# A DeltaNet head's rounds: both pieces of the next head's projection at one place, ahead of the transposes

## The chip, the cores and the metric

The kernel runs on all 8 cores of one Trainium2 chip, each core on its own 128 of the 1024 output tokens, with no traffic between cores. The metric is device time in microseconds of the slowest core; the median of several executions is compared.

## The reference

One decoder layer in float32: a token mixer of two branches, then cross-attention, then a feed-forward block. The change lies in the first branch, a chunked gated DeltaNet with 8 heads of 128, over 16 chunks of 64 tokens. For each chunk a unit lower triangular matrix is inverted, as a product of powers:

```python
def unit_lower_inverse(n):
    t = jnp.eye(C) + n
    p = n
    for _ in range(int(math.log2(C)) - 1):
        p = p @ p
        t = t + t @ p
    return t
...
k, v, q = silu(causal_conv(x @ w_in))        # l2-normalised k and q
n = -(k * beta) @ k.T * decay                # strictly lower, per chunk
t = unit_lower_inverse(n)
# then a scan over the chunks: state <- g * state + k_dec.T @ (u - w @ state)
```

## The kernel before, in words

Each core works out the branch for a frame of 1024 positions that ends with its own tokens, head by head; `pe_step`, `act_step`, `dve_step` and `pool_step` are the instruction streams of one head `g` on TensorE (PE), ScalarE (ACT), VectorE (DVE) and GpSimd (POOL). The engines run their own streams in order and meet at semaphores, so on PE the order is what is written out by hand.

Three strands are woven into one head step on PE:

- **The factor** of head `g`. Sixteen 64x64 blocks lie as eight tiles with two blocks each on their diagonal. After a preparation (lines 788 to 837) come six rounds `r` (lines 840 to 883). A round has two groups `j` of four tiles. PE multiplies the power by itself and by the sum so far (lines 858, 860 and 863, into the PSUM tiles DA and DB). ACT copies the new power out of PSUM (line 1048, `pT_copied`, one copy for each group), DVE adds to the sum (line 1156). In the first five rounds PE then turns four tiles of the power (the transposes of line 873, into DC, `p_turned`), and ACT (line 1053, for group 0) and DVE (line 940, for group 1) spread them into `p_full`, the stationary operand of the next round's products.
- **The chain** of head `g - 1`, a scan over its tiles: `pe_link` issues one link in each of four slots of a round: after either group of products, right after the transposes, and at the round's end. A link waits for a small ACT or DVE instruction that the link before it released (lines 567, 587, 595). The first head step has no chain, since there is no head before it.
- **The projection** of head `g + 1`: 40 pieces, of three matmuls each (`three`, lines 232 to 234: a float32 product out of a high and a low part), 512 columns wide for the 32 pieces of k and v, 260 for the 8 of q. `share()` issues the pieces of the next stretch of `CUTS`, a hand-written list with one stretch for each of 18 places. Stretches 5 to 14 belong to the first five rounds, two a round: the first place is after both groups of products and their links, **ahead of the wait for `pT_copied` and the transposes**; the second is **behind the transposes and the third link, ahead of the fourth link and the next round's products**. In the before version a round has one piece at either place; the fifth round has one and three, all four of q. The last head step (`g` = 7) has no next head; it fills its places from another list, `EARLY_CUTS`.

The round's core, as PE meets it:

```python
last.then_inc(s.dd_done, 1)                   # products of group j
pe_link(k, pe, chain_bank, g - 1, slot(r, j))
...
share()                                       # first place
if r == 5:
    continue
pe.wait_ge(s.pT_copied, 10 * g + 2 * r + 2)
...                                           # four transposes
last.then_inc(s.p_turned, 1)
pe_link(k, pe, chain_bank, g - 1, slot(r, 2))
share()                                       # second place
pe_link(k, pe, chain_bank, g - 1, slot(r, 3))
```

Of the kernel before, what the change touches and what calls it, by code (L numbers as in the profile page):

```python
# [622 lines left out]
def deltanet(nc, k, a):  # L623
    with ExitStack() as ctx:
# [110 lines left out]

        PIECES = 5 * KT

        CUTS = (0, 4, 6, 12, 18, 24, 25, 26, 27, 28, 29, 30, 31, 32, 33, 36, 37, 38, PIECES)

        V0_COPIED, V1_COPIED = 1, 3  # L740

        def pieces(pe, h, i0, i1):


            for i in range(i0, i1):
                n, f, m = (i // (2 * KT), i // KT % 2, i % KT)
                w = use(h, n, f)
                if m == 0:
                    if f == 0:
                        pe.wait_ge(k.w_split, unit(h, n) + 1)  # L750
                    wait_read(pe, w - 2)
                if n == Q:
                    out = bank(w)[:, 0:2 * Q_N].rearrange("p (s n) -> p s n", s=2)
                    last = turned_unit(k, pe, unit(h, n), out, k.xh, k.xl, lambda x, m: q_places(x[:, m, :]), m, m + 1)
                else:
                    last = turned_unit(k, pe, unit(h, n), bank(w), k.xh, k.xl,
                                       lambda x, m: x[:, m, f * HALF:(f + 1) * HALF], m, m + 1)
                if m == KT - 1:
                    last.then_inc(s.half_done if f == 0 and n != Q else k.w_used, 1)
# [17 lines left out]
        def pe_step(pe, g):  # L777
            h, b = g + 1, g % 2
            cut = iter(range(len(CUTS) - 1))

            def share():
                i = next(cut)
                if h == HEADS:
                    early(pe, EARLY_CUTS[i], EARLY_CUTS[i + 1])
                else:
                    pieces(pe, h, CUTS[i], CUTS[i + 1])
            share()
# [1404 lines left out]
def hybrid_layer(nc, a, weights, out):  # L2192
    k = Names()
    k.weights = weights
    with ExitStack() as ctx:
# [29 lines left out]
        with ExitStack() as dn:  # L2225
            def sbd(name, shape, dt=F32):
                return dn.enter_context(nc.sbuf_tensor(name, shape, dt))
            k.neg_strict = sbd("neg_strict", [P, P])
            k.ident_2 = sbd("ident_2", [P, CHUNK])
            k.beta, k.lnb, k.gam, k.gtot, k.gl = (sbd(n, [P, HEADS, TT]) for n in ("beta", "lnb", "gam", "gtot", "gl"))  # L2230
            k.cw = sbd("cw", [P, CONV * 3 * HEADS])
            k.own_place = sbd("own_place", [P, OWN_CHUNKS, P])
            k.own_mask = sbd("own_mask", [P, OWN_CHUNKS, P])
            k.xpad = [sbd(f"xpad{i}", [P, CONV - 1 + SEQ]) for i in range(2)]
            k.kT = [sbd(f"kT{i}", [P, SEQ]) for i in range(2)]
            setup(nc, k, a)
            k.PP = pp.enter_context(nc.psum_tensor("PP", [P, 1024], F32))
            k.DC = pp.enter_context(nc.psum_tensor("DC", [P, 1024], F32))
            deltanet(nc, k, a)
# [106 lines left out]
```

## Time and profile before

| | us |
|---|---|
| median of 3 runs | 927.74 |
| the runs | 927.74, 926.13, 1003.88 |
| the profiled execution, its time | 926.71 |
| its span on core 0, the slowest | 925.3 |
| spans of the eight cores | 910.7 to 925.3 |
| first head step with rounds (core 0) | from about 60 to 104 |
| six head steps with chain and projection | from about 104 to 447, some 57 each |

The times of the profile are microseconds from the span's start on core 0, unless another core is named. One row of a timeline is one instruction, or several of one kind in a row (x8). A float32 matmul shows as two records, so that four products are x8. Matmuls overlap in the array: a row's duration is that of one matmul through the array, and what one costs the engine is the distance from its start to the next one's.

### The profile page before, as it was taken

The page shows a single profiled execution, that of the slowest core. Times are in us where ns is not written, and L with a number is a line of the kernel's source. Part 1 is how long each engine was busy: PE and PEld are TensorE (multiplying, and loading weights), DVE is VectorE, ACT ScalarE, POOL GpSimd, SP SyncE. Part 2 cuts the span into 40 slices and gives each one's busy share as a digit, 9 for nine tenths or more (in the row PEclk, how much of TensorE's full clock was granted, in tenths as well). Part 3 has the DMA queues.
Part 4 walks back from the last instruction along what each step waited for, and adds up shares of the span by engine and source line. Part 5 has one row for each costly group of instructions (what it writes and reads, how often), then busy time and mean ns, then how long its engine had stood idle before and what let it go on. Part 6 is the DMA issues. An engine that isn't in the chain of part 4 may idle for free.

```text
span 925.3 us, 16167 instructions; the slowest of 8 cores (910.7 to 925.3 us)
## 1 busy us (share of the span) xinstructions
PE 873.0 (94%) x5072; PEld 740.6 (80%) x5072; DVE 624.2 (67%) x987; ACT 506.1 (55%) x910; POOL 48.3 (5%) x63
## 2 busy tenths in 40 slices
PE   5999999999999999999898999998999999799996
PEld 4887888888888888888677889986777797588885
DVE  4466675856758567585755837768867974778776
ACT  5255454555455554555545355549676865657573
POOL 0020020200102001020100000000000000000000
PEclk9999999999999999999999999999999999878887
DMA  8400100100010000101111337556678996599990
GB/s 252 162 35 12 36 23 24 47 24 25 24 46 25 24 24 24 46 24 47 48 46 52 108 99 249 182 160 208 222 231 264 338 335 224 159 278 323 326 323 24
DMA packets 34113, 118.47 MB, mean 128 GB/s; under 512 B 4208, under 2 KB 5616, under 8 KB 34032
## 3 DMA queue, kind: packets, MB, share of 16 engines
q1 hardware_dynamic: 33024, 113.78, 38.1%
q0 software_dynamic: 1008, 3.67, 1.5%
q8 instruction: 44, 0.72, 0.3%
q14 instruction: 37, 0.30, 0.1%
HBM read 116.91 MB, written 0.52 MB: 127 GB/s over the span
## 4 chain that ended last, share of the span: by engine, by line
PE 83%; DVE 6%; ACT 4%; issue 4%; DMA 3%; ACTq 0%; DVEq 0%; SPq 0%
PE PP L232 7%; PE PP L234 7%; PE PP L233 7%; PE PP L253 5%; PE PP L255 5%; PE PP L254 5%; PE DA L860 3%; DMA raw<-in_weights 3%; PE DB L860 2%; PE ai_p L233 2%; PE ai_p L234 2%; PE ai_p L232 2%; PE DC L873 2%; PE DA L803 2%; DVE wlo L227 2%
## 5 line engine op out<-in xcount | busy, mean ns | idle before, releaser
L227 DVE TENSOR_TENSOR wlo<-raw,whi 128x1024 fp32r<-128x1024 f32 x115 | 141.0, 1245 | 55.3 <-ACT whi L222 53.7
L232 PE MATMUL PP<-xh,whi 128*128 128x512 f32 (+2 forms) x320 | 125.8, 393 | 2.1 <-ACTq L1214 1.4
L222 ACT ACTIVATE whi<-raw 128x1024 fp32r<-128x1024 f32 x115 | 118.6, 1052 | 14.9 <-DMA raw<-in_weights 10.8
L234 PE MATMUL PP<-xh,wlo 128*128 128x512 f32 (+2 forms) x320 | 115.7, 362 | 0.0
L233 PE MATMUL PP<-xl,whi 128*128 128x512 f32 (+2 forms) x320 | 115.3, 360 | 0.0
L253 PE MATMUL PP<-whi,xh 128*128 128x512 f32 x166 | 70.7, 426 | 4.9 <-DVE wlo L227 3.6
L234 PEld LDWEIGHTS PP<-xh,wlo 128*128 128x128 f32 x320 | 60.2, 188 | 9.8
L255 PE MATMUL PP<-whi,xl 128*128 128x512 f32 x166 | 67.7, 408 | 0.0
L232 PEld LDWEIGHTS PP<-xh,whi 128*128 128x128 f32 x320 | 60.6, 189 | 8.7 <-issue 2.4
L254 PE MATMUL PP<-wlo,xh 128*128 128x512 f32 x166 | 67.5, 407 | 0.0
L233 PEld LDWEIGHTS PP<-xl,whi 128*128 128x128 f32 x320 | 60.7, 190 | 6.0
L1053 ACT ACTIVATE dn_p_full<-DC 64x256 f32<-64x256 f32 x80 | 30.2, 378 | 42.3 <-PE DC L873 41.8
L227 DVE TENSOR_TENSOR xl<-raw,xh 128x1024 fp32r<-128x1024 f32 x38 | 45.2, 1221 | 6.6 <-ACT xh L222 5.6
L253 PEld LDWEIGHTS PP<-whi,xh 128*128 128x128 f32 x166 | 33.0, 199 | 13.2 <-issue 7.3
L253 PE MATMUL PP<-xh 128*128 128x512 f32 x90 | 39.7, 441 | 2.4 <-DVE xl L227 1.7
L222 ACT ACTIVATE xh<-raw 128x1024 fp32r<-128x1024 f32 x38 | 38.7, 1049 | 5.5 <-DMA raw<-in_weights 3.0
L595 DVE SCALAR_TENSOR_TENSOR K<-K,gtot_e,DA 128x128 f32<-128x128 f32 x42 | 14.6, 348 | 38.8 <-PE DA L546 38.8
L940 DVE COPY dn_p_full<-DC 64x256 f32<-64x256 f32 x80 | 34.1, 426 | 8.3 <-PE DC L873 7.1
L255 PEld LDWEIGHTS PP<-whi,xl 128*128 128x128 f32 x166 | 32.8, 198 | 7.4
L860 PE MATMUL DA<-dn_pd,dn_p_full 128*128 128x128 f32 x256 | 36.1, 284 | 2.3 <-ACT dn_p_full L1053 2.3
L254 PEld LDWEIGHTS PP<-wlo,xh 128*128 128x128 f32 x166 | 33.0, 199 | 6.2 <-issue 0.2
L255 PE MATMUL PP<-xh,xl 128*128 128x512 f32 x90 | 37.2, 414 | 0.0
(411 smaller groups left out, 2052.0 us busy)
## 6 DMA issues: line engine op xcount, KB each, us to landing
raw<-in_weights SPq DMA_DIRECT2D x153, 512.0 KB, 5.3
pr<-in_weights SPq DMA_DIRECT2D x20, 512.0 KB, 8.6
oa<-in_weights SPq DMA_DIRECT2D x10, 512.0 KB, 7.5
qT<-in_weights SPq DMA_DIRECT2D x10, 512.0 KB, 8.2
ga<-in_weights SPq DMA_DIRECT2D x10, 512.0 KB, 8.7
xn<-in_x_frame SPq DMA_DIRECT2D x8, 512.0 KB, 12.1
turned_p<-in_ln_g POOLq DMA_DIRECT2D x3, 512.0 KB, 5.5
turned_p<-in_ln_b POOLq DMA_DIRECT2D x3, 512.0 KB, 7.9
```

The costliest lines, as they stand in the source:

```text
L222: act.activation(split_part(k, u, 0), tiles(k.raw[raw_slot(u)]), ACT.Copy).then_inc(k.w_rounded, 1)
L227: dve.tensor_tensor(split_part(k, u, 1), tiles(k.raw[raw_slot(u)]), split_part(k, u, 0).bitcast(F32), ALU.subtract).then_inc(k.w_split, 1)
L232: pe.matmul(out, w_hi, x_hi, start=first, stop=False)
L233: pe.matmul(out, w_hi, x_lo, start=False, stop=False)
L234: return pe.matmul(out, w_lo, x_hi, start=False, stop=last)
L253: pe.matmul(out, h, hi[:, c, :], start=first and i == 0, stop=False)
L254: pe.matmul(out, h, lo[:, c, :], start=False, stop=False)
L255: done = pe.matmul(out, l, hi[:, c, :], start=False, stop=last and i == 1)
L803: last = pe.matmul(ch(DA, c), ch(kT[b], c), ch(kT[b], c), start=True, stop=True)
L860: last = pe.matmul(tiles(out, CHUNK), p_full[:, c, :], pd[:, :, i, j, :], start=True, stop=True)
L940: last = copy(diag(p_full, e, j), turned[:, :, BLOCKS[e]])
L1053: spread_p(lambda out, src: act.activation(out, src, ACT.Copy), 0)
```

## The change

The list of cuts is changed, nothing else. In each of the first four rounds the piece of the second place goes to the first, which then has two; in the fifth round the three go there, and it has four. The second place is empty in all five. The order of the pieces among themselves stays, the number of them too. It applies to the seven head steps that have a next head (`g` = 0 to 6): 5 rounds each, 35 rounds.

```diff
-        CUTS = (0, 4, 6, 12, 18, 24, 25, 26, 27, 28, 29, 30, 31, 32, 33, 36, 37, 38, PIECES)
+        CUTS = (0, 4, 6, 12, 18, 24, 26, 26, 28, 28, 30, 30, 32, 32, 36, 36, 37, 38, PIECES)
```

## Rows read from the trace of the kernel before

**Rows 1.** Cores: span and mean granted TensorE clock.

```profile
core 0: 925.3 us, clock 0.971
...
core 3: 911.1 us, clock 0.993
```

**Rows 2.** Windows, core 0: busy us of each engine, granted clock, DMA share.

```profile
60.00:104.00 44.00, 41.35 (x285) 34.61 (x283) 26.29 (x53) 23.09 (x50) 4.89 (x4) 1.00 0.08 25
...
218.00:275.00 57.00, 56.19 (x388) 48.93 (x389) 38.07 (x78) 29.56 (x70) 5.04 (x4) 1.00 0.09 29
```

**Rows 3.** PE's waits, 104 to 447 us: total, times, longest.

```profile
PE DA L546 <- ACT K L567: 3.7, 12, 0.4
PE DA L803 <- ACT DA L1002: 1.0, 5, 0.2
PE DA L541 <- DVE K L587: 0.6, 2, 0.3
```

**Rows 4.** Timeline, PE, a second round: start, duration, line, count, idle before.

```profile
248.27 1.13 PE L860 MATMUL DB<-dn_pd,dn_p_full 128*128 128x128 f32 x8
...
249.38 0.47 PE L232 MATMUL PP<-xh,whi 128*128 128x512 f32 x1
249.69 0.39 PE L233 MATMUL PP<-xl,whi 128*128 128x512 f32 x1
249.92 0.40 PE L234 MATMUL PP<-xh,wlo 128*128 128x512 f32 x1
250.16 0.60 PE L873 MATMUL DC<-ident,dn_pd 128*128 128x128 f32 x4
250.59 0.39 PE L541 MATMUL DA<-K,dn_nT 128*128 128x128 f32 x2
...
251.28 0.40 PE L234 MATMUL PP<-xh,wlo 128*128 128x512 f32 x1
252.06 0.46 PE L546 MATMUL DA<-K,dn_kn 128*128 128x128 f32 x2 [0.39 <-ACT K L567]
252.40 1.13 PE L860 MATMUL DA<-dn_pd,dn_p_full 128*128 128x128 f32 x8
```

**Rows 5.** Timeline, ACT, the same round.

```profile
249.50 0.39 ACT L1048 ACTIVATE dn_pd<-DB 128x256 f32<-128x256 f32 x1 [0.64 <-PE DB L860]
250.85 0.77 ACT L1053 ACTIVATE dn_p_full<-DC 64x256 f32<-64x256 f32 x2 [0.97 <-PE DC L873]
251.64 0.28 ACT L567 ACTIVATE K<-DA 128x128 f32<-128x128 f32 x1
```

**Rows 6.** ACT's idle before line 1053, 104 to 447 us: releaser, us, times.

```profile
  PE DC L873: 31.1, 30
```

**Rows 7.** Timeline, PE, rounds of the first head step.

```profile
82.40 0.39 PE L234 MATMUL PP<-xh,wlo 128*128 128x512 f32 x1
82.73 0.63 PE L873 MATMUL DC<-ident,dn_pd 128*128 128x128 f32 x4
...
84.58 1.13 PE L860 MATMUL DA<-dn_pd,dn_p_full 128*128 128x128 f32 x8 [0.53 <-ACT dn_p_full L1053]
...
96.28 0.63 PE L873 MATMUL DC<-ident,dn_pd 128*128 128x128 f32 x4 [0.26 <-ACT dn_pd L1048]
```

**Rows 8.** Timeline, ACT, the same stretch.

```profile
83.45 0.77 ACT L1053 ACTIVATE dn_p_full<-DC 64x256 f32<-64x256 f32 x2 [0.87 <-PE DC L873]
```

**Rows 9.** Timeline, PE, a fifth round.

```profile
266.70 0.28 PE L232 MATMUL PP<-xh,whi 128*128 128x260 f32 x1
...
267.07 0.28 PE L232 MATMUL PP<-xh,whi 128*128 128x260 f32 x1
...
267.58 0.46 PE L545 MATMUL DB<-K,dn_x 128*128 128x128 f32 x2
```

**Rows 10.** Windows, core 2, from 460 to 480 us.

```profile
460.00:470.00 10.00, 6.35 (x39) 4.72 (x37) 9.44 (x19) 5.69 (x14) 4.16 (x4) 1.00 0.19 54
470.00:480.00 10.00, 10.00 (x49) 8.91 (x49) 2.38 (x7) 2.46 (x7) 0.00 (x0) 0.66 0.17 52
```

## The prediction, made before the changed kernel ran

> **What bounds the kernel now.** I read the spans and clocks of the cores first. All eight agree within 1.6%, and on the slowest one the profiled execution took 926.7 us, 1.4 us more than its span [rows 1]. Then the windows by head step: in the six steps with chain and projection PE is busy 56.2 of 57 us, DVE 38 and ACT 30, at a granted clock of 1.00 and with the DMA engines a tenth used [rows 2]. So PE sets the pace there, and no transfer does. But a busy PE says little of waits of half a microsecond, as matmuls overlap; the list of PE's waits shows what it stood still for. Over these six steps (343 us) its three largest groups come to 5.3 us, a fourth to 0.3, and none is a wait of the transposes (line 873) [rows 3]. So ahead of the transposes PE hardly ever waits. That can mean that the copy they need is long done, or that the piece ahead of them covers it just so. The timelines of one round tell which.
>
> **One round, place by place.** I take a second round of the fourth head step. At the first place, the second group's products start at 248.27, the piece's matmuls at 249.38, 249.69 and 249.92, the transposes at 250.16 [rows 4]. ACT's copy of the second group runs from 249.50 to 249.89 [rows 5]. The transposes could thus start at about 250.0: the one piece covers that wait with some 0.15 us over. There is no hole for a second one.
>
> At the second place the transposes set off a path that PE can't shorten. ACT begins the spread 0.69 us after the transposes' start, takes 0.77, copies the chain's value in 0.28 (done at 251.92), and the fourth link follows on PE at 252.06, the products at 252.40 [rows 4, 5]. From transposes to products that is 2.24 us. PE's own work in it is the transposes (0.43), one link (0.22), a piece (0.70 behind a little lead-in, its last matmul from 251.28 to 251.51) and another link. So PE stood still from 251.51 to 252.06 with the piece in place. The path hangs on the transposes alone: in all 30 rounds of these steps ACT's idle time ahead of the spread was ended by them, 31.1 us in 30 times, or 1.04 us in each [rows 6]. ACT is waiting there, it isn't late.
>
> The first head step has no chain and shows the bare path: transposes at 82.73, spread from 83.45 to 84.22, products at 84.58. That is 1.85 us, and 0.36 us of it lies between the spread's end and the products. PE waited 0.53 us for the spread, again with a piece in place [rows 7, 8].
>
> So in each round there are two dependent stretches, one on either side of the transposes, and one piece lies in each. Neither piece costs much where it is.
>
> **The change part by part.**
>
> Removed from the second place: one piece in rounds one to four, three in the fifth. What they cover is then bare. As products or link wait for the spread anyway, the time from the transposes to the next products stays what it is (1.85 to 2.4 us), and PE's idle time in it grows by the pieces' length. The gain is nothing. Work removed from there would pay only if PE arrived at the products last; of the bounds, the lower is 0 and the upper is 0.36 us a round (the tail behind the spread, if it were the queued piece that made it [rows 7, 8]). I take 0, since in the first head step PE had been idle for 0.53 us when that tail began and paid it all the same.
>
> In the fifth round three pieces leave. The third of them starts at 267.07, ends 0.37 us later at 267.44, and the link starts at 267.58 [rows 9], so here the cover is nearly full. It is still a path of spread and chain copy that ends at the link, and its length from the transposes stays.
>
> Added at the first place: the same pieces, ahead of the transposes. There PE has no idle time to give, so the transposes come later by the whole of the added work, and all that hangs on them does too.
> - A k or v piece behind another one: three matmuls at 0.23 to 0.24 us (249.69, 249.92, 250.16), 0.70 us [rows 4].
> - A q piece: from 266.70 to 267.07, 0.37 us [rows 9]; three of them 1.11 us.
>
> The sum by head step:
> - With chain (six of them): 4 x 0.70 + 1.11 = 3.91 us. Together 23.5 us.
> - The first one: there the one piece ends at about 82.63 and the transposes start at 82.73 [rows 7], so 0.10 us of idle time takes up part of the second piece: 4 x 0.60. In the fifth round the idle time is 0.3 (0.26 of it a wait for ACT's copy [rows 7]): 0.8. Together 3.2 us.
> - The last one (`g` = 7) uses the other list: 0.
>
> The sum is 26.7 us. What else the moved instructions touch: the pieces issue no DMAs, and their waits (the weights' lower half, the bank's last reader) stand on the first piece of a product, which in rounds one to five doesn't move: v's second half begins in the first round at the first place, q in the fifth at the first place, as before. v's product is finished earlier, but ACT reaches its copy only behind the spread. The SP and POOL queues are not passed. No later stage gives time back: behind the DeltaNet the order and the transfers are tied to the same semaphores, so all of it shifts.
>
> On the profiled execution: 926.7 + 26.7 = **953.4 us**, 2.9% more. That execution lies 1.0 us below the median of the three runs and between the two that agree; I leave the forecast on it.
>
> **The rivals.**
>
> *The order doesn't matter* (not slower): if the second place's wait ended with something that doesn't follow the transposes, for instance a chain copy released by an earlier link, later transposes would shorten that wait by what they are late, and each round would keep its length. The time would be 927. It decides at the point where ACT starts the spread: before the transposes' end plus a signal, or right at it. For it speaks only that the fourth link often waits for the chain and not for the spread [rows 3]; but that chain copy stands behind the spread in ACT's order. Against it: [rows 6].
>
> *The tail is paid early*: with nothing queued behind the third link PE would have its waits worked off when the spread ends. Up to 0.36 us in the 23 rounds where the spread is last (by the timelines the first, third and fourth round of six steps, and five in the first step) gives back 8.3 us: 945. Against it stands the first head step, as said.
>
> *The last stage runs at a higher clock*: core 0 ends at a mean clock of 0.971 and core 3 at 0.993, with a span that is 14 us shorter [rows 1]. If the longer and emptier DeltaNet left all cores as core 3 is, it would be 953.4 - 14 = 939. Nothing ties the two stages but the time between them.
>
> *The clock falls in the rounds*: with the change PE stands still for some 0.8 to 1.4 us at a stretch in each of 35 rounds. After a stretch in which PE was busy 6.35 of 10 us, core 2 shows a granted clock of 0.66 over 10 us, which is 6.8 us at half speed (1.2 in place of 2.4 GHz) and up to 3.4 us lost [rows 10]. Once in each of the seven steps makes 24 us on top: 977. It decides on whether the rounds get as empty as that stretch. They don't by the rows: a round of the first head step has such holes already, and the clock there is 1.00 [rows 2, 7]. The Trainium skill (TensorE: Matmul & The Clock Gate, section "A second HAM failure mode: psum-queue depth-cycling") tells of a kernel whose many small pauses between groups of matmuls made the clock swing between its two levels; by it this rival would be the likelier one, and by the first head step's row it isn't.
>
> **How the numbers follow.** The forecast, 953, has 0.80; the order doesn't matter 0.04, the tail 0.05, the last stage's clock 0.05, the falling clock 0.04, and faster by something unseen 0.02. The forecast's own spread is small, 949 to 958: the pieces' length is read to 0.02 us, the idle time ahead of the transposes to 0.1 in 35 rounds (3.5 us), and a fall of the clock by the last head step comes or goes with 3.4. The range takes in the rivals down to the last stage's clock and the tail, with a few us above: **941 to 960**. Within 2% is about what a measurement of this kernel can't tell from no change: up to 946. That gives slower 0.84 (forecast and falling clock), same 0.14 (order, tail, last stage), faster 0.02.
>
> **What would show it.** In the changed trace the transposes start 0.7 us later in a round, counted from the products ahead of them (1.1 in the fifth); from the transposes to the next products it is the same 1.85 to 2.4 us; PE's waits for the spread and the chain's copy come to some 0.7 us more in each round and head the list of its waits; a head step with chain takes 61 us in place of 57, the first one 47 in place of 44, the last one the same. ACT's idle time ahead of the spread, 1.04 us a round now, becomes some 1.8. Wrong it is if the time from the transposes to the products shrinks, if the transposes don't move by the whole piece, or if the granted clock inside the 35 rounds isn't 1.00.

## The result: slower by 3.1%

The changed kernel takes 956.99 us (median of 4 runs, 951.81 to 957.63), the kernel before 926.93 (median of 4): 30.1 us more, a ratio of 1.0313 (95% interval 1.0269 to 1.0356). The ratio leaves out one slow execution of each kernel (1003.88 before, 957.63 changed), which the medians hold. Forecast were 953.4, with 941 to 960. The profiled execution took 951.8 us, 25.1 more than that of before. Its slowest core is core 3, and the lines of the changed kernel are that core's unless another is named.

In the list of PE's waits in the six steps with chain the three largest groups came to 5.3 us before [rows 3]. In the changed kernel (107 to 472 us; releaser, us in total, times, longest) the list is led by four kinds of links of the chain, 26.9 us. All but 1.4 us of it stands at the second place, once in each of the 30 rounds (the rest are six waits of line 546 between the products of the fourth rounds, which were there before too):

```profile
PE DA L541 <- DVE K L587: 8.2, 12, 1.0
PE DA L546 <- ACT K L567: 7.9, 12, 1.1
PE DB L545 <- ACT K L567: 6.8, 6, 1.4
PE DA L532 <- DVE K L595: 4.0, 6, 0.7
```

The same second round as in [rows 4], in the changed kernel on PE (start, duration, line, count, idle before):

```profile
259.74 1.13 PE L860 MATMUL DB<-dn_pd,dn_p_full 128*128 128x128 f32 x8
...
261.16 0.39 PE L233 MATMUL PP<-xl,whi 128*128 128x512 f32 x1
...
262.08 0.40 PE L234 MATMUL PP<-xh,wlo 128*128 128x512 f32 x1
262.32 0.60 PE L873 MATMUL DC<-ident,dn_pd 128*128 128x128 f32 x4
262.75 0.39 PE L541 MATMUL DA<-K,dn_nT 128*128 128x128 f32 x2
264.23 0.46 PE L546 MATMUL DA<-K,dn_kn 128*128 128x128 f32 x2 [1.08 <-ACT K L567]
264.56 1.13 PE L860 MATMUL DA<-dn_pd,dn_p_full 128*128 128x128 f32 x8
```

and on ACT, with ACT's idle time ahead of all 30 spreads below it (view of line 1053, 107 to 472 us):

```profile
260.96 0.39 ACT L1048 ACTIVATE dn_pd<-DB 128x256 f32<-128x256 f32 x1 [0.64 <-PE DB L860]
263.01 0.77 ACT L1053 ACTIVATE dn_p_full<-DC 64x256 f32<-64x256 f32 x2 [1.67 <-PE DC L873]
263.81 0.28 ACT L567 ACTIVATE K<-DA 128x128 f32<-128x128 f32 x1
```

```profile
  PE DC L873: 54.3, 30
```

From the second group's products to the transposes it is 2.58 us, where it was 1.89 [rows 4]: 0.69 more. From the transposes to the next products it is 2.24 us, as before. ACT's copy for the transposes is done at 261.35, and they start 0.97 us later, behind the second piece; ACT idles 1.81 us ahead of a spread in place of 1.04 [rows 6], and PE stands still for 1.08 us behind the third link. A fifth round in the kernel before (core 0), then the same in the changed kernel, then a round of its first head step, on PE:

```profile
263.95 1.06 PE L860 MATMUL DB<-dn_pd,dn_p_full 128*128 128x128 f32 x8
...
265.67 0.60 PE L873 MATMUL DC<-ident,dn_pd 128*128 128x128 f32 x4
```

```profile
277.50 1.06 PE L860 MATMUL DB<-dn_pd,dn_p_full 128*128 128x128 f32 x8
...
280.35 0.60 PE L873 MATMUL DC<-ident,dn_pd 128*128 128x128 f32 x4
...
282.25 0.46 PE L545 MATMUL DB<-K,dn_x 128*128 128x128 f32 x2 [1.08 <-ACT K L567]
```

```profile
83.83 0.40 PE L234 MATMUL PP<-xh,wlo 128*128 128x512 f32 x1
84.07 0.60 PE L873 MATMUL DC<-ident,dn_pd 128*128 128x128 f32 x4
85.89 1.13 PE L860 MATMUL DA<-dn_pd,dn_p_full 128*128 128x128 f32 x8 [1.22 <-ACT dn_p_full L1053]
```

In the fifth round it is 2.85 us from the second group's products to the transposes, where it was 1.72: 1.13 more. In the first head step PE now waits 1.22 us for the spread where it waited 0.53 [rows 7]; from transposes to products it is 1.82 us (1.85). A head step with chain holds 61 us (228.8 to 289.8) where it held 57 [rows 2], with PE as busy as before (a row of a window: its stretch and length, the busy us of PE, PEld, which is PE's weight loads, DVE, ACT and POOL, the granted clock, the DMA engines' share and GB/s):

```profile
228.80:289.80 61.00, 56.49 (x389) 49.70 (x389) 38.16 (x77) 29.56 (x70) 5.05 (x4) 1.00 0.08 27
```

**What the rounds don't explain.** Cores: span and mean granted clock in that execution.

```profile
core 0: 938.1 us, clock 0.993
core 1: 945.5 us, clock 0.987
...
core 3: 950.4 us, clock 0.972
...
core 7: 944.8 us, clock 0.988
```

Core 3 runs its last stage at a lower clock (granted 0.81 from 843 to 935 us, where core 0 has 1.00), as core 0 did before (0.81 from 817 to 910 us; mean clocks in [rows 1]). Cores 1 and 7 are some 7 us behind core 0, and 4.4 us of that they lose in the first head step. Core 7 there:

```profile
95.00:100.00 5.00, 3.91 (x32) 3.70 (x32) 1.57 (x5) 2.11 (x6) 0.00 (x0) 1.00 0.01 3
100.00:105.00 5.00, 4.61 (x36) 4.04 (x37) 1.41 (x4) 1.47 (x3) 0.00 (x0) 0.78 0.00 0
105.00:110.00 5.00, 5.00 (x33) 4.53 (x34) 2.38 (x4) 0.38 (x1) 0.00 (x0) 0.50 0.26 61
110.00:115.00 5.00, 5.00 (x21) 4.11 (x21) 3.42 (x7) 2.24 (x6) 0.00 (x0) 0.70 0.11 46
```

Behind the fifth round of the first head step, from 102.8 us on, when the sixth round's products had begun (100.39), the granted clock was 0.5, 1.2 GHz, for 10.2 us; inside the 35 rounds it was 1.00 on all cores. In two other executions the slowest core had a mean clock of 0.967 and a span of 955 to 956 us, where cores at 0.972 to 0.973 had 948 to 954: as if one core had both, the fall and the lower clock at the end. Those executions have no trace, so this reading of the median is inferred.

### The profile page after: what moved, and what is told of

Its sections match the earlier page's. It is cut to its first block, busy times and chain, and to the rows that moved or that the text cites. A ratio compares the mean times of both kernels' runs of the same rounds, so it can differ in the third digit from the quotient of the medians.

```text
span 950.4 us, 16167 instructions; the slowest of 8 cores (937.3 to 950.4 us)
## 1 busy us (share of the span) xinstructions
PE 873.1 (92%) x5072; PEld 745.6 (78%) x5072; DVE 624.2 (66%) x987; ACT 505.9 (53%) x910; POOL 48.3 (5%) x63
## 4 chain that ended last, share of the span: by engine, by line
PE 82%; DVE 5%; issue 5%; ACT 5%; DMA 3%; DVEq 0%; ACTq 0%; SPq 0%
PE PP L232 7%; PE PP L234 7%; PE PP L233 7%; PE PP L253 5%; PE PP L255 5%; PE PP L254 5%; PE DA L860 3%; PE DB L860 2%; DMA raw<-in_weights 2%; PE ai_p L233 2%; PE ai_p L234 2%; PE ai_p L232 2%; PE DC L873 2%; PE DA L803 1%; PE DA L546 1%
## 5 line engine op out<-in xcount | busy, mean ns | idle before, releaser
L232 PE MATMUL PP<-xh,whi 128*128 128x512 f32 (+2 forms) x320 | 122.9, 384 | 2.1 <-ACTq L1214 1.4
L1053 ACT ACTIVATE dn_p_full<-DC 64x256 f32<-64x256 f32 x80 | 30.1, 377 | 68.4 <-PE DC L873 67.9
```

Of the source, the lines that this page charges most:

```text
L232: pe.matmul(out, w_hi, x_hi, start=first, stop=False)
L1053: spread_p(lambda out, src: act.activation(out, src, ACT.Copy), 0)
```

## The experiments

Two distances in the traces measure the change without the last stage: between the first products (line 858) of the first and the second head step, and of the second and the last. They are means over the eight cores of the profiled execution; a head step with a fall of the clock stands in brackets. All experiments change the cuts alone, and the diffs below are against the kernel before. Medians stand against the kernel before on the same chip: 920.9 for e_before_rounds, e_behind, e_first_old and e_first_only; 921.1 for e_changed, e_better, e_fifth_only and e_first_four; 927.8 for e_first_fifth and e_better_two. A fall is a granted clock of 0.5 near 100 us, on so many of the eight cores; it lasted 10.2 us, in e_better_two 3.4.

| kernel | first head step | six steps | falls | median | against before |
|---|---|---|---|---|---|
| before | 52.9 | 340.0 | 0 | 926.9 | |
| changed | 55.7 (60.0 with a fall) | 363.4 | 2 | 957.0 | +30.1 |
| e_changed, the same again | 55.7 (60.1) | 363.5 | 1 | 947.4 | +26.3 |
| e_before_rounds | 55.6 | 354.2 | 0 | 941.4 | +20.5 |
| e_behind | 52.9 | 342.7 | 0 | 923.0 | +2.1 |
| e_first_old | 52.8 | 363.5 | 0 | 943.1 | +22.2 |
| e_first_only | 55.6 (60.1) | 340.1 | 2 | 927.1 | +6.2 |
| e_first_four | 55.0 | 340.2 | 0 | 922.3 | +1.3 |
| e_first_fifth | 53.5 (57.9) | 340.1 | 5 | 931.8 | +4.0 |
| e_fifth_only | 53.4 (57.9) | 346.7 | 6 | 931.3 | +10.2 |
| e_better | 52.5 | 337.6 | 0 | 918.0 | -3.1 |
| e_better_two | 52.5 (54.1) | 337.2 | 2 | 924.8 | -3.0 |

**e_before_rounds: does the place ahead of the transposes matter?**

```diff
-        CUTS = (..., 24, 25, 26, 27, 28, 29, 30, 31, 32, 33, 36, ...)
+        CUTS = (..., 28, 29, 29, 30, 30, 31, 31, 32, 32, 33, 36, ...)
```

> The second place is emptied in rounds one to four, but the four pieces go to the stretch ahead of the first round and not ahead of the transposes; the fifth round is as before. Shift theory (work that leaves the second place bares a path that stays as long, and costs its own length wherever PE had no idle time): the rounds stay 4.8 to 5.5 us long, the stretch ahead of them grows by 4 x 0.70 = 2.8 us in each of seven head steps, together 19.6 us, so about 947. Place theory (the loss is that the transposes come later in each round): the transposes come no later here, so 927 to 930. Clock theory (a fall of the granted clock in the first head step adds 4 to 5 us on some cores): the first head step's rounds are as empty at the second place as in the changed kernel, but shorter; a fall may be seen there or not.

It took 20.5 us more (ratio 1.0246, 1.0212 to 1.028). The second round of the fourth step, core 0:

```profile
261.84 0.60 PE L873 MATMUL DC<-ident,dn_pd 128*128 128x128 f32 x4
262.28 0.39 PE L541 MATMUL DA<-K,dn_nT 128*128 128x128 f32 x2
263.75 0.46 PE L546 MATMUL DA<-K,dn_kn 128*128 128x128 f32 x2 [1.08 <-ACT K L567]
```

With nothing at the second place and one piece at the first, from the transposes to the fourth link it is 1.91 us, as with a piece (1.90, [rows 4]). The rounds stay as long, and the stretch ahead of them pays: 14.2 us over the five such stretches between the first products of the second and the last step (2.84 each, forecast 2.8), 2.7 for the second step's, and the first step's own stands ahead of its first product, which starts at 78.6 us on core 0, where it was 75.5. Together that is 20.0. So the loss comes with the emptied second place, wherever else a busy PE does the work; in the changed kernel it shows at the first place because the pieces went there. The place theory falls.

**e_behind: the mirror image.**

```diff
+        CUTS = (..., 24, 24, 26, 26, 28, 28, 30, 30, 32, 32, 36, ...)
```

> The mirror image: the first place is emptied, both pieces of rounds one to four and all four of the fifth stand at the second place. Shift theory: the transposes can start only 0.15 to 0.2 us earlier, since they wait for ACT's copy; at the second place two pieces of 0.70 us make PE's own work 0.5 to 0.65 us longer than the path in rounds one, three and four, about 0.2 in round two, 0.3 in the fifth; in the first head step the path has room for it. Some 1.7 us in each of six head steps, 10 us in all: about 937. Place theory (only what stands ahead of the transposes costs): 927 or a few us less.

2.1 us more (ratio 1.0035, 1.0018 to 1.0052), a fifth of what the shift theory's sum said. The second round of the fourth step, core 0:

```profile
250.90 0.63 PE L873 MATMUL DC<-ident,dn_pd 128*128 128x128 f32 x4 [0.40 <-ACT dn_pd L1048]
251.36 0.39 PE L541 MATMUL DA<-K,dn_nT 128*128 128x128 f32 x2
...
252.75 0.40 PE L234 MATMUL PP<-xh,wlo 128*128 128x512 f32 x1
252.98 0.39 PE L546 MATMUL DA<-K,dn_kn 128*128 128x128 f32 x2
```

Two pieces fit here almost without idle time and without loss: 2.08 us from transposes to link in place of 1.90, against transposes 0.13 us earlier (1.76 behind the products; 1.89 in [rows 4]). In the first head step, where PE waited with a piece in place, it cost nothing. In the first and third round the same work ran over the path (2.30 us to the products in place of 1.82). I had undercounted the gain at the first place above all in the fourth round: there the piece stood behind a link that waits for ACT, and without it the transposes come 0.60 us earlier (1.76 us behind the second group's products in the fourth step, 2.36 before). So the same move in the two directions isn't the same: behind the transposes there was room, ahead of them none.

**e_first_old and e_first_only: the change in two parts** (a second list for `g == 0`). e_first_old has the changed list, and that of before for the first head step; e_first_only has it the other way round.

```diff
+                    pieces(pe, h, *((FIRST_CUTS if g == 0 else CUTS)[i:i + 2]))
```

> The change in the six head steps with a chain; the first head step keeps the cuts of before. Shift theory: 23.3 us on top of before, about 950. Clock theory: no core's granted clock falls between 75 and 110 us, so no core ends above some 951 and the median lies 5 to 7 us under that of the changed kernel (957); without a part of the clock it lies only 3 us under it (954).

> The change in the first head step alone. Shift theory: 2.9 us on top of before, about 930 on each core. Clock theory: some cores show a granted clock of 0.5 for some 10 us near 105 us and are 4 to 5 us behind the others by the second head step; where such a core is also one of those with the lower clock at the end, the run takes 934 to 935.

The six steps: 22.2 us more (1.0254, 1.0234 to 1.0274) and no falls. The first step alone: 6.2 us more (1.0072, 1.0054 to 1.0089), 2.8 by its length and 4.5 more on the cores where the clock fell.

> The changed kernel once more, beside the parts of it on one chip. Shift theory alone: 26.7 us over before. With the clock: on some cores a granted clock of 0.5 near 105 us and 4 to 5 us more there, so that a run's slowest core is some 28 to 31 us over before; the sum of the two parts run so far (the six head steps with chain, 22.2 us, and the first head step, 6.2 us) says 28.4.

The whole, on another chip than its two parts: 26.3 us more (1.0289, 1.0269 to 1.0308). That is not the 28 to 31 expected with a fall, but what the rounds give without one. One core did fall, and in the profiled execution it ended only 1.6 us behind the next (945.7 and 944.1): a run loses by a fall only what that core then ends behind the others.

**e_fifth_only, e_first_four, e_first_fifth: which round makes the clock fall.** In e_fifth_only all head steps have the fifth round's part of the change, the others the first head step alone.

```diff
+        CUTS = (..., 30, 31, 32, 36, 36, 37, 38, PIECES)          # e_fifth_only
+        FIRST_CUTS = (..., 24, 26, 26, 28, 28, 30, 30, 32, 32, 33, 36, ...)   # e_first_four
+        FIRST_CUTS = (..., 30, 31, 32, 36, 36, 37, 38, PIECES)    # e_first_fifth
```

> The fifth round's part of the change alone, in all seven head steps: all four q pieces ahead of the transposes. Shift theory: 1.11 us in each of six head steps and 0.8 in the first, 7.5 us over before. Place theory with a threshold (the path behind has room up to its own length and three pieces covered it only in part): less, some 3 us. Clock theory: if it is the fifth round's empty place that makes the clock fall in the first head step, some cores show 0.5 near 105 us.

> The first head step alone, and of its rounds the first four: two pieces ahead, none behind; the fifth round as before. Shift theory: 4 x 0.60 = 2.4 us over before on each core. Clock theory: if the four rounds make the clock fall, some cores show 0.5 near 100 to 105 us and lose 4 to 5 us, a run takes 5 to 6 us more than before; if it takes the fifth round too, no core shows it and the run takes 2.4 us more.

> The first head step's fifth round alone: its four q pieces stand ahead of the transposes, all else is as before. Shift theory: 0.6 to 0.8 us over before, no difference that can be measured. Clock theory, after the runs so far (a granted clock of 0.5 for 10.2 us near 102 us on six of eight cores with the fifth rounds' part of the change, on none with the first four rounds' part): this one round makes the clock fall on most cores, the first head step is 4.4 us longer on each of them, and a run takes 4 to 5 us more than before.

The first four rounds: 1.3 us (1.0027, 1.0005 to 1.0049), 2.2 by the trace, no fall. The fifth alone: 0.6 us by its length, and five of eight cores fall and lose 4.4. Its median was 4.0 us up, but its four runs go from 923.3 to 933.8, too far apart for a verdict; what the round costs is read from the trace alone. In all steps, the fifth round cost 10.2 us (1.0119, 1.0092 to 1.0146): 6.7 in the six steps (1.11 each, as forecast), 0.6 in the first; the rest is put down to the falls. Ahead of a fall PE was no emptier than where none came. e_first_fifth, core 0, with a fall behind it, and core 1 of the same execution, without:

```profile
90.00:100.00 10.00, 8.25 (x64) 7.17 (x62) 3.87 (x9) 6.11 (x13) 0.00 (x0) 1.00 0.19 54
100.00:110.00 10.00, 10.00 (x66) 8.74 (x65) 3.65 (x7) 1.13 (x4) 0.00 (x0) 0.57 0.18 53
...
90.00:100.00 10.00, 8.26 (x64) 7.18 (x62) 3.54 (x9) 5.78 (x13) 0.00 (x0) 1.00 0.19 54
100.00:110.00 10.00, 10.00 (x85) 8.66 (x84) 6.62 (x13) 3.40 (x9) 0.00 (x0) 1.00 0.15 53
```

e_before_rounds, core 0, without a fall:

```profile
90.00:100.00 10.00, 7.25 (x55) 6.09 (x54) 4.97 (x11) 5.93 (x14) 0.00 (x0) 1.00 0.16 52
```

So the changed fifth round of the first head step is what brings these falls of 10.2 us, on some cores and not on others with the same instructions. In it four narrow q pieces stand ahead of the transposes and a hole behind them, with only narrow products and transposes after it; with all four behind the transposes (e_behind) nothing fell. What of it decides, and why on some cores only, stays open.

**e_better and e_better_two: pieces where PE was idle.** Two behind in the second round, later pieces moved up.

```diff
+        CUTS = (..., 24, 25, 26, 27, 29, 30, 31, 31, 33, 34, 37, 38, 39, PIECES)        # e_better
+        CUTS = (..., 24, 25, 26, 27, 29, 30, 31, 32, 34, 35, 38, 39, 40, PIECES)        # e_better_two
+        FIRST_CUTS = (..., 24, 25, 27, 28, 30, 31, 32, 33, 35, 36, 39, 40, 40, PIECES)  # both
```

> The cuts go by where the trace of before shows PE idle: the second round has one piece ahead and two behind the transposes (0.55 us were idle behind), the fourth none ahead and a v and a q piece behind, later q pieces move up; the first head step has two behind in its first, second and fourth rounds. Shift theory: the second round grows by 0.06, the fourth shrinks by some 0.5, and one q piece (0.36) leaves the end of each of six head steps: 0.8 us each, 4.9 us, and three q pieces of the first head step, 1.1 us; together 6 us faster than before, 0.6%. If PE's idle time behind the transposes isn't room for more work, it is no faster than before.

> As the better order before, but the fourth round has a v piece ahead and two q pieces behind, so that two q pieces leave the end of each of six head steps. Without a piece ahead the fourth round's third link waited for DVE's update of the state, and it shrank by 0.12 us in place of 0.5. Shift theory: the second round grows by 0.03, the fourth stays, 0.72 us leave the end: 0.7 us in each of six head steps and 0.4 in the first: 4.5 us faster than before, where the better order before was 2.8 us faster by its trace.

Both are faster than the kernel before by some 0.3%, and so than the changed one: ratios to before of 0.9973 (0.9962 to 0.9983) and 0.9972 (0.9951 to 0.9993). By the traces 2.8 and 3.2 us are gained, about half and seven tenths of the forecasts. In e_better the fourth round's third link waited for DVE's update of the state, as its earlier transposes no longer hid it. Two cores of e_better_two show a fall of 3.4 us in the first head step, though its fifth round has one piece ahead and three behind, as before, and e_better with the same first list shows none: the changed fifth round isn't the only way to a fall. The second round held to the sum: with two pieces behind it is 2.06 us from transposes to link with no idle time left, and 2.28 to the next products, where it was 2.24.

## Why the prediction held, and where it didn't

- **No room at the first place.** Held: the transposes moved by 0.69 us in the second round for a piece forecast at 0.70; 1.13 us in the fifth for a forecast of 1.11.
- **The second place's path stays.** Held: 2.24 us in both kernels; 25.5 us of waits there; 1.81 us of ACT's idle time for a forecast of 1.8. e_before_rounds shows the path bare.
- **The sum.** 23.4 us in six steps (forecast 23.5), 2.8 in the first (3.2), nothing in the last: 26.2 for 26.7. The first step was put 0.4 us too high: its first four rounds gave 2.2 for 2.4 and its fifth 0.6 for 0.8.
- **"The clock falls in the rounds."** The step that set this aside failed. I gave it 0.04 and argued from the first head step of before, whose rounds had such holes at a clock of 1.00 [rows 2, 7]. Inside the 35 rounds the clock did stay at 1.00, but it fell right behind the changed fifth round of just that step, on some cores, for 4.4 us on each. Nor was it the fall of the rival, once in each of seven steps. How empty PE is was the wrong measure: 7.25 us busy of 10 brought no fall, 8.25 did, and 8.26 on another core didn't. The Trainium skill (TensorE: Matmul & The Clock Gate, section "A second HAM failure mode: psum-queue depth-cycling") tells of small pauses between groups of matmuls that made the clock swing; here a swing followed such a pause in the first head step alone, and none came in the six steps with chain.
- **The distance of 3.6 us.** The median, 957.0, lies that far above the forecast and 3.9 above the 26.2 that the rounds give on top of before. That falls make most of the 3.9, on cores that also run their last stage at 0.81, is inferred. In the profiled execution the slowest core had no fall, and it took 25.1 more; in e_changed, where no core showed 0.81, the whole took 26.3 more. That the median lies in the range all the same is in part luck: the few us above the sum were left for the reading of the rows and for a fall by the last head step, not for this one.
- **The order doesn't matter, the tail is paid early.** Refuted: the path from transposes to products is within 0.03 us of before in the rounds shown. **The last stage's clock** stayed in play: the change left some cores at 0.81 there, as before, and core 3 ended 12.3 us behind core 0 (950.4 and 938.1), where core 0 had ended 14.2 us behind core 3 [rows 1].

## What to carry to other kernels

Where a dependent path on other engines stands on either side of a step, filler work is worth the idle time of the place it fills: read, for each place, when the awaited result is done and when the engine gets there. Work moved out of a place whose path stays, and is now bare, costs its whole length wherever else a busy engine takes it; two places with a piece each aren't the same as one with two. The list of waits shows room only where the engine still waits with the filler in place: the 0.55 us that were left in the second round took another piece of 0.70 us for 0.04 us (e_better).

## What wasn't expected of the hardware

PE's granted clock fell to 0.5 for 10.2 us behind a single round with four narrow matmul groups and a hole of 1.22 us, on one to six of eight cores from kernel to kernel, while such a hole in each of four rounds in a row (e_before_rounds, 7.25 us busy of the last 10) left it at 1.00. Two cores of one execution with the same instructions and the same busy time (e_first_fifth, 8.25 and 8.26 of 10) differed: one fell, the other didn't.
